# w_in loaded by column groups, index groups first, with the sample's index scores beside the remaining loads and conversions

### What is the reference?

```python
def project(x, pos, norm_g, w_in, q_norm_g, kv_norm_g, w_uq, w_uk):
    h = rmsnorm(x, norm_g)
    z = jnp.einsum('btd,de->bte', h, w_in)          # 1024 -> 2792 columns
    (c_q, c_kv, k_pe, gate_a, q_b, k_b, v_b, q_idx, k_idx, w_idx, gate_b) = jnp.split(z, offs, axis=-1)
    ...
def dsa_attend(k, v, k_idx, pos_k, rel_bias, n_top, q, q_idx, w_idx, pos_q):
    dots = jnp.einsum('bthd,bsd->bths', q_idx, k_idx) * (IDX_DIM ** -0.5)
    score = jnp.einsum('bths,bth->bts', jax.nn.relu(dots), w_idx)
    score = jnp.where(chunk_admissible(pos_q, pos_k)[None], score, -jnp.inf)
    _, sel = lax.top_k(score, n_top)                # 256 keys of a row
    ...                                             # attention over the selected keys
def reference(...):
    # for prompt and sample: project, mla_attend over all keys, dsa_attend over selected keys,
    # combine: gated outputs, one projection w_out, residual; then a final rmsnorm
```

### What was edited?

The 24 pieces of w_in are now 8 row blocks of each of three column sets: first the columns of the groups g3 and g4 (index keys, index queries, k and v), then g0 and g1, then g2 and g5. The first 8 pieces are loaded and converted in the setup; the other 16 become tasks of the plan (`ldw` on SyncE, `cvw` on VectorE and GpSimd), and each projection group waits only for its own set. The tile x of S is loaded third and its normalisation made within the setup. The plan puts hT, g3, g4 and qi of S first, then the scores, with the other projections of S beside them. Staging moves out of the part of `sc` that the first chunks write; the index-key buffers get a home of their own; one more cache buffer `cf[2]` lies outside `sc`, so that the third load of the cache waits no longer for the bisection's end. The padding memsets of VectorE go to GpSimd, other constants (`consts`) and w_uv are loaded later, and a scratch area is cut to make room.

```diff
-    nc = bass.Bass("TRN2", target_bir_lowering=False)
+    nc = bass.Bass("TRN2", target_bir_lowering=False, dynamic_dma_scratch_size=1024)
...
-    cf = [sb("cf%d" % j, [128, 1664], F32)[:] for j in range(2)] + [sc[:, 384:2048], sc[:, 2432:4096]]
+    cf = [sb("cf%d" % j, [128, 1664], F32)[:] for j in range(3)] + [sc[:, 2432:4096]]
+    kif_t = sb("kif", [128, 4, 4, 64], F32)
...
+            if i == S and name in ("g3", "g4", "g0", "g1", "g2", "g5"):
+                prev = {"g3": None, "g4": "g3", "g0": "g4", "g1": "g0", "g2": "g1", "g5": "g2"}[name]
+                if name in ("g0", "g2"):
+                    last = 14 if name == "g0" else 22
+                    out += [("DVE", ("cvw", last)), ("POOL", ("cvw", last + 1))]
...
+        if k == "ldw":
+            return [(cv_engine(s_[1] - 5), ("cvw", s_[1] - 5))] if s_[1] >= 13 else []
+        if k == "cvw":
+            return [("SP", ("ldw", s_[1]))] + ([(cv_engine(s_[1]), ("cvw", s_[1] - 2))] if s_[1] >= 10 else [])
...
     target = {}
-    spread(target, 0.0, 3.0, *one(*[("c", n, S) for n in ("x0", "x1", "x2")]))
-    place_proj(target, S, 3.0, 35.0, None)
+    for en, name in (("ACT", "x0"), ("DVE", "x1"), ("POOL", "x1"), ("DVE", "x2")):
+        finished[(en, ("c", name, S))] = 0.0
+    place_proj(target, S, 0.0, 6.0, None, ("hT", "g3", "g4", "qi"))
+    place_proj(target, S, 34.0, 66.0, None, ("g0", "g1", "g2", "g5", "kT", "ql0", "ql1", "qpe", "qb", "qp"))
     for c in range(9):
-        t0 = 30.0 + 8.0 * c
+        t0 = 6.0 + 8.0 * c
...
-    spread(target, 20.0, 90.0, *one(*[("wout", k) for k in range(8)] + [("bias", 0), ("bias", 1)]))
-    target[("x", 0)] = 20.0
-    target[("load", 0)] = target[("load", 1)] = 120.0
-    spread(target, 90.0, 95.0, *one(*[("c", n, 0) for n in ("x0", "x1", "x2")]))
-    place_bisect(target, S, 100.0, 180.0)
-    place_proj(target, 0, 100.0, 180.0, 1)
+    for k in range(8, 24):
+        target[("ldw", k)] = 1.6 * (k - 8)
+        target[("cvw", k)] = 6.0 + 1.6 * (k - 8)
+    target[("consts",)] = 28.0
+    target[("wuv",)] = 12.0
+    spread(target, 36.0, 76.0, *one(*[("wout", k) for k in range(8)] + [("bias", 0), ("bias", 1)]))
+    target[("x", 0)] = 40.0
+    target[("load", 0)] = 60.0
+    target[("load", 1)] = target[("load", 2)] = 100.0
+    spread(target, 68.0, 73.0, *one(*[("c", n, 0) for n in ("x0", "x1", "x2")]))
+    place_bisect(target, S, 78.0, 158.0)
+    place_proj(target, 0, 78.0, 158.0, 1)
...
         elif name in ("g0", "g1", "g2", "g3", "g4", "g5"):
...
             if i == S:
-                pe.wait_ge(*at("wcomb", 3))
+                last = {"g3": 6, "g4": 6, "g0": 14, "g1": 14, "g2": 22, "g5": 22}[name]
+                pe.wait_ge(*at("cv", last))
+                pe.wait_ge(*at("cv", last + 1))
...
-    WST = [sc[:, 0:1024], sc[:, 1024:2048], sc[:, 2048:3072], sc[:, 3072:4096], cf[0][:, 0:1024], cf[1][:, 0:1024]]
-    W_COLS = [(0, 1024), (1024, 2048), (2048, 2792)]
+    WST = [as_f32(KT[:, 4:8, :, :]), as_f32(KT[:, 8:12, :, :]), XB[1][:], sc[:, 3072:4096], sc[:, 2048:3072], sc[:, 1024:2048]]
+    W_SETS = [[(1440, 1696, 1440, 1.0), (1696, 2208, 1768, 0.125), (2208, 2280, 1696, 1.0)], [(0, 928, 0, 1.0)],
+              [(928, 1440, 928, 0.125), (2280, 2792, 2280, 1.0)]]
...
     def dve_setup(ve):
-        ... wq scaled, wuv, all even pieces converted, ahead of the constants
+        dve_c(ve, "x1", S)
+        ... wq scaled
+        dve_c(ve, "x2", S)
+        for k in range(0, 8, 2):
+            convert_w(ve, k)
...
-        for j in range(3):
-            e.memset(qbT_r[j][64:128, 0:4, :], 0.0)
-            e.memset(qbT_r[j][0:64, 4:8, :], 0.0)
...
     def pool_setup(po):
...
+        e.memset(qiT[:], 0.0)
+        po.wait_ge(*at("cst"))
+        pool_c(po, "x1", S)
+        for home in qbT_r + qpeT_r:
+            last = e.memset(home[:], 0.0)
+        last.then_inc(sig("pool_set", "ppad"), 1)
+        po.wait_ge(*at("smallw"))
+        for k in range(1, 8, 2):
+            convert_w(po, k)
...
     def dve_acc(...):
-            if c == 0:
-                if i == S:
-                    ve.wait_ge(*at("cv", 22))
-                    ve.wait_ge(*at("cv", 23))
+            if i == S and c in (2, 4, 6):
+                for k in {2: (5,), 4: (15, 20), 6: (14, 19)}[c]:
+                    ve.wait_ge(*at("cv", k))
...
     def sp_setup(sp):
...
+        e.dma_start(out=xb("x", S), in_=xs).then_inc(...)
...
+        for k in range(6):
+            sp_ldw(sp, k)
         for n in range(4):
             sp_kif(sp, n)
+        for k in range(6, 8):
+            sp_ldw(sp, k)
...
+    def sp_ldw(sp, k):
+        kc, c0 = k % 8, 0
+        if k >= 6:
+            sp.wait_ge(*at("cv", w_before(k)))
+        for (a, b) in [(1440, 2280)] if k < 8 else [(0, 928)] if k < 16 else [(928, 1440), (2280, 2792)]:
+            sp.e.dma_start(out=WST[w_slot(k)][:, c0:c0 + b - a], in_=d_win[kc * 128:(kc + 1) * 128, a:b]).then_inc(
+                sig("ld_w%d" % w_slot(k), "ld_w", k, by=16), 16)
+            c0 += b - a
...
     def sp_load(sp, n):
-        elif n in (2, 3):
+        elif n == 3:
             sp.wait_ge(*at("mb", S))
```

More of the change, by code:

```diff
@@ L186, in bankb @@
         return bank(j).bitcast(BF16)
-    kif = [cf[0][:, 0:256], cf[0][:, 256:512], cf[0][:, 512:768], cf[0][:, 768:1024]]
-    kif = [k.rearrange("p (a b) -> p a b", a=4) for k in kif]
+    kif = [kif_t[:, j, :, :] for j in range(4)]
     kic = [KT[:, 0:4, :, :].rearrange("p a b c -> p a (b c)"), mb[:, 0:2048].rearrange("p (a b) -> p a b", a=4)]
@@ L354, in after @@
                 C("DVE", "x2", u[1]) if u[0] == "x" else C("SP", "yc", u[1])
+            if n == 1:
+                out.append(("POOL", ("cvw", 23)))
             if n == 2:
@@ L362, in after @@
             p = before(i)
-            for e, n in {"hT": [("DVE", "x2")], "g0": [("ACT", "hT")], "kT": [("DVE", "g0c"), ("POOL", "g0c"), ("POOL", "g3")],
+            for e, n in {"hT": [("DVE", "x2")], ("g3" if i == S else "g0"): [("ACT", "hT")], "kT": [("DVE", "g0c"), ("POOL", "g0c"), ("POOL", "g3")],
                          "ql0": [("DVE", "kT")], "ql1": [("DVE", "kT")], "qpe": [("DVE", "kT")], "qp": [("DVE", "qpe")],
@@ L422, in after @@
                     if en == "SP" and i == S:
-                        C("POOL", "g3", i)
+                        C("POOL", "g3", i), C("POOL", "g0c", i)
             elif name == "g4":
@@ L474, in after @@
                     out.append(("DVE", ("mask", i - 2)))
+                if i == S and h == 0 and c in (4, 6):
+                    out.append(("DVE", ("cvw", 20)) if c == 4 else ("POOL", ("cvw", 19)))
             return out
@@ L537, in after @@
         if k == "load":
-            return [("POOL", ("kidx", 7, 3))] if s_[1] == 0 else [("DVE", ("bias", 1)), ("SP", ("load", 0))]
+            return [("DVE", ("bias", 1))] if s_[1] == 1 else []
+        if k == "ldw":
+            return [(cv_engine(s_[1] - 5), ("cvw", s_[1] - 5))] if s_[1] >= 13 else []
+        if k == "cvw":
+            return [("SP", ("ldw", s_[1]))] + ([(cv_engine(s_[1]), ("cvw", s_[1] - 2))] if s_[1] >= 10 else [])
+        if k == "wuv":
+            return []
+        if k == "consts":
+            return [("SP", ("ldw", 23))]
         raise AssertionError(s_)
@@ L611, in one, with place_proj @@
         return [(s_, 1.0) for s_ in ss]
-    def place_proj(target, i, a, z, nxt):
+    def place_proj(target, i, a, z, nxt, names=("hT", "g0", "g1", "g2", "g3", "g4", "g5", "kT", "ql0", "ql1", "qpe", "qb", "qi", "qp")):
         w = {"hT": 1.5, "kT": 1.5, "ql0": 1.2, "ql1": 1.2, "qpe": 1.0, "qp": 1.0, "qb": 1.0, "qi": 1.0}
-        names = [n for n in ("hT", "g0", "g1", "g2", "g3", "g4", "g5", "kT", "ql0", "ql1", "qpe", "qb", "qi", "qp")
-                 if has_idx(i) or n not in ("g4", "qi")]
+        names = [n for n in names if has_idx(i) or n not in ("g4", "qi")]
         end = sum(w.get(n, 2.4) for n in names) + 2.0
@@ L686, in stream_units @@
                         m = k // 4
-                        out += [("load", 2), ("load", 3)] if m == 0 else []
+                        out += [("load", 3)] if m == 0 else []
                         out.append(("cast", m))
@@ L747, in tk_bank @@
         return bankb((4, 7)[tk_no[s_] % 2])
-    wq = [XB[0][:], XB[1][:]]
+    wq = [cf[0][:, 0:1024], cf[1][:, 0:1024]]
     uqT = mb[0:64, 0:4096].bitcast(F32).rearrange("p (h j) -> p h j", h=8)
@@ L1071, in tensor_program, with w_slot, w_before, convert_w @@
                 pe_sfin(pe, *s_[1:])
-    WST = [sc[:, 0:1024], sc[:, 1024:2048], sc[:, 2048:3072], sc[:, 3072:4096], cf[0][:, 0:1024], cf[1][:, 0:1024]]
-    W_COLS = [(0, 1024), (1024, 2048), (2048, 2792)]
+    as_f32 = lambda ap: ap.rearrange("p a b c -> p (a b c)").bitcast(F32)
+    WST = [as_f32(KT[:, 4:8, :, :]), as_f32(KT[:, 8:12, :, :]), XB[1][:], sc[:, 3072:4096], sc[:, 2048:3072], sc[:, 1024:2048]]
+    W_SETS = [[(1440, 1696, 1440, 1.0), (1696, 2208, 1768, 0.125), (2208, 2280, 1696, 1.0)], [(0, 928, 0, 1.0)],
```

(102 more changed lines are left out.)

21 lines of the change are left out of this document (9 added, 12 removed).

### What does the profiler show before the change?

The page is one execution under the profiler, slowest core; times in us unless marked ns, Lnnn a source line. Parts: engine busy times, 40 slices in busy tenths (PEclk is TensorE's granted clock), DMA queues, the critical chain, the costliest instruction groups (busy, mean ns, idle before and its releaser), DMA issues.

```text
span 1391.2 us, 27776 instructions; the slowest of 8 cores (1386.1 to 1391.2 us)
## 1 busy us (share of the span) xinstructions
PE 997.0 (72%) x7908; PEld 533.4 (38%) x7908; DVE 914.3 (66%) x2200; ACT 980.1 (70%) x1720; POOL 314.4 (23%) x768
## 2 busy tenths in 40 slices
PE   3056640299989977777877878887878787977766
PEld 3032220167765534343434443433334343433332
DVE  1555577633335777877777887878776787777541
ACT  2045757555555767776878888798979999898864
POOL 2373210055421133222122211211121111120100
PEclk9577555599999988998999999999989999999988
DMA  8743110187712111011011010101010101000000
GB/s 222 253 116 93 44 50 0 50 271 198 198 57 75 54 53 54 19 38 51 16 39 49 9 52 1 54 4 51 1 53 2 46 9 46 8 16 1 16 1 16
DMA packets 61716, 83.10 MB, mean 60 GB/s; under 512 B 19200, under 2 KB 39424, under 8 KB 61568
## 3 DMA queue, kind: packets, MB, share of 16 engines
q1 hardware_dynamic: 61568, 81.33, 19.5%
HBM read 68.15 MB, written 13.09 MB: 58 GB/s over the span
## 4 chain that ended last, share of the span: by engine, by line
PE 45%; ACT 17%; issue 16%; DVE 13%; DMA 4%; POOL 2%; SPq 2%; DVEq 1%; ACTq 0%; POOLq 0%
PE psx L780 7%; ACT sb_mb L1647 6%; ACT sb_P L1655 5%; PE psx L874 4%; PE psx L976 4%; ACT sb_rr L1634 3%; PE psx L978 3%; DVE sb_sc L1321 3%; PE psx L1030 3%; PE psx L1023 3%; PE psx L895 2%; DMA sb_cf<-w_in 2%; PE psx L966 2%; PE psx L967 2%; PE psx L1001 2%
## 5 line engine op out<-in xcount | busy, mean ns | idle before, releaser
L1655 ACT ACTIVATE sb_P<-psx 128x512 bf16<-128x512 f32 x676 | 402.0, 604 | 145.3 <-PE psx L952 57.5
L1379 DVE TENSOR_SCALAR_CACHE_REDUCE sb_mb<-sb_sc,sb_bis 128x1664 bf16<-128x1664 f32 (+13 forms) x159 | 243.7, 1533 | 90.5 <-POOL sb_bis L1767 87.1
L1634 ACT ACTIVATE sb_rr<-psx,sb_wabs 128x512 f32<-128x512 f32 (+4 forms) x376 | 240.7, 645 | 50.9 <-DVE sb_sc L1321 24.3
L1321 DVE SCALAR_TENSOR_TENSOR sb_sc<-sb_rr,sb_wsgn,sb_sc 128x512 f32<-128x512 f32 (+4 forms) x329 | 229.2, 697 | 56.9 <-ACT sb_rr L1634 46.9
L1647 ACT ACTIVATE sb_mb<-sb_sc,sb_bis 128x2464 bf16<-128x2464 f32 (+14 forms) x145 | 209.5, 1445 | 38.6 <-DVE sb_bis L1397 30.3
L780 PE MATMUL psx<-sb_w_in_b,sb_hT 128*128 128x512 bf16 (+2 forms) x800 | 180.9, 373 | 15.8 <-ACT sb_hT L1543 3.5
L895 PE MATMUL psx<-sb_KT,sb_qiT 128*128 128x512 bf16 (+3 forms) x304 | 110.5, 365 | 49.9 <-ACT sb_rr L1634 39.0
L1023 PE MATMUL psx<-sb_KA_ckv,sb_P 128*128 128x129 bf16 x1088 | 107.1, 223 | 44.6 <-ACT sb_P L1655 40.9
L1023 PEld LDWEIGHTS psx<-sb_KA_ckv,sb_P 128*128 128x128 bf16 x1088 | 75.3, 99 | 115.8 <-issue 96.1
L1761 POOL TENSOR_TENSOR sb_bis<-sb_bis,sb_wid 128x1 f32<-128x1 f32 x126 | 47.5, 377 | 306.8 <-DVE sb_bis L1397 306.7
L976 PE MATMUL psx<-sb_qbT,sb_KT 128*128 128x512 bf16 x272 | 109.3, 402 | 7.0 <-DVE sb_mb L1406 5.7
(11 more groups left out here) (236 smaller groups left out, 1835.9 us busy)
## 6 DMA issues: line engine op xcount, KB each, us to landing
sb_xb<-xp SPq DMA_DIRECT2D x32, 512.0 KB, 4.9
y_p<-sb_xb SPq DMA_DIRECT2D x16, 512.0 KB, 2.7
sb_sc<-w_in SPq DMA_DIRECT2D x12, 512.0 KB, 7.6
sb_cf<-c_kidx SPq DMA_DIRECT2D x32, 128.0 KB, 2.5
sb_cf<-c_ckv SPq DMA_DIRECT2D x16, 256.0 KB, 3.6
sb_cf<-c_k SPq DMA_DIRECT2D x16, 256.0 KB, 4.0
sb_cf<-c_v SPq DMA_DIRECT2D x16, 256.0 KB, 5.0
sb_sc<-c_ckv SPq DMA_DIRECT2D x16, 256.0 KB, 3.1
```

What stands on the lines that cost most here:

```text
L1321: e.scalar_tensor_tensor(out=dst, in0=rr[no % 2][:, 0:n], scalar=wsgn[:, h:h + 1], in1=dst, op0=ALU.mult, op1=ALU.add).then_inc(sig("dve_i ...
L1379: e.tensor_scalar(out=t["mb"][:, 0:nd], in0=t["sc"][:, 0:nd], scalar1=bis[:, 0:1], scalar2=None, op0=ALU.is_ge, op1=ALU.add, accum_out=bis ...
L1634: e.activation(out=rr[no % 2][:, 0:n], in_=w_bank("dot", key)[:, 0:n], func=AF.Relu, scale=wabs[:, h:h + 1]).then_inc(sig("act_idx", "rr", ...
L1655: e.activation(out=Pt[no % 3][0:f["nk"], :], in_=bank(no % 2)[0:f["nk"], :], func=AF.Exp).then_inc(sig("act_att", "P", no), 1)
```

### How long did it take before?

| | before |
|---|---|
| time, median of 3 (lowest to highest) | 1394.11 us (1391.12 to 1395.1) |
| the profiled execution: its time / span of its slowest core | 1392.77 / 1391.2 us |
| busy, share of the span: PE / PEld / DVE / ACT / POOL | 72% / 38% / 66% / 70% / 23% |
| moved by DMA | 83.10 MB, mean 60 GB/s |

### What was predicted before the run?

The prediction took the kernel up to about 270 us as one chain, from w_in's loads to bisection. 1394 - 48 (earlier scores) + 10 (work beside them) - 1 (third cache load) gave about 1355 us, range 1342 to 1372.

### Did it help?

Change in run time: -1.2%.

| | before | after |
|---|---|---|
| time, median | 1394.11 us (1391.12 to 1395.1, 3 runs) | 1376.82 us (1376.58 to 1377.51, 4 runs) |
| ratio | | 0.9882, 95% interval 0.9862 to 0.9901 |
| span of the slowest core in the profiled execution | 1391.2 us | 1375.3 us |

A fourth run of the kernel before, 1424.96 us, fell into a slower state of the chip and is left out here.

A forecast was written before the change was run, and what follows sets the result against it.

The forecast's parts named there:

- where the kernel is bound: Up to about 270 us: one chain of w_in's loads, constants and normalisation on VectorE, projections, scores, bisection.
- the earlier start: Scores begin after a third of w_in: first accumulation at 42 us, 48 us earlier.
- bisection and all behind it keep their length: From the end of the scores on: bisection, mask and all that follows were expected to last as long as before.
- A gain of 1 us from the third cache load: At the stream's start: having the third cache load in hand gives perhaps 1 us.
- the pace of a chunk without other work: In the scores: a chunk with nothing beside it takes 10.5 us, eight take 84 us.
- the term for work beside the scores: Projections g0, g1, g2, g5 of S and sixteen conversions beside the scores add 10 us: scores last 109 us.
- The mechanism named for the other side: In the scores: key loads wait behind w_in pieces, engines crowd; 17 us chunks give 1400 us; chance of slower 0.04.

The follow-up runs named there:

- keys in hand: The changed kernel with two cache loads behind the last key load, x ahead of the stores, and key casts reading only pieces loaded in the setup: 1369.7 us.

### Why was the prediction wrong?

**The main cause of the measured time.** The scores start 56.6 us earlier, since they need a third of w_in now (median of the cores, 95.5 and 38.8 us), and their first three chunks of 512 keys last 36.4 us longer (46.6 and 83.0 us), as they now share the engines and SyncE's list with the rest of w_in, its conversions, the other projections and loads for later stages. The 20 us that remain reach the start of the attention over the cache whole (19.6 us earlier in the median, 16.9 on the last core), and the kernel ends 17 us earlier, as the slowest core counts.

**Right: where the kernel is bound, and the earlier start.** The prediction took the start as one chain up to about 270 us, and put the first accumulation at 42 us. It came at 39. The gain that it gave to this, 48 us, was too small, as it counted from 90 us, the edge of a window without accumulations; the first one of the kernel before came at 95.5. With this read rightly the same sum gives 1349 us, still farther from the measured time, so this slip made the miss smaller by luck. That bisection and all behind it keep their length held: 82.5 and 83.1 us from the start of the last chunk to the first exp, 1116.1 and 1116.9 us from there to the end. A gain of 1 us from the third cache load, also in the sum, does not show in these two lengths.

**Right: the pace of a chunk without other work.** 10.5 us were forecast, and the casts of two later chunks stand 10.4 us apart (143.66 and 154.06 us).

**Wrong: the term for work beside the scores.** For the projections and conversions that now lie beside the scores the prediction said "I put that at 10 us more", which made 109 us of scores, ending near 151. From the first accumulation to the start of the last chunk (chunk 8, the new keys) it was 131.3 us, where before it was 94.9: not 10 but 36 us more. This one term accounts for the miss. The 10 us had no working behind them; the slowing that was known, of the first half of the scores before, came from a stretch in which all of w_in had landed and the DMA share was 0.44 and then 0.32. After, the stretch from 38 to 70 us has a DMA share of 0.96 (288 GB/s), and every engine's list holds tasks that wait for loads. Stretches after: window and length, then busy time and count of TensorE, its weight loads, VectorE, ScalarE and GpSimd, then the granted clock, the DMA share and GB/s:

```profile
38.00:70.00 32.00, 13.11 (x82) 5.14 (x82) 15.36 (x30) 9.90 (x19) 22.90 (x21) 0.61 0.96 288
70.00:105.00 35.00, 20.99 (x114) 9.87 (x110) 14.28 (x32) 13.03 (x25) 19.27 (x15) 0.63 0.48 143
105.00:127.00 22.00, 16.47 (x90) 6.26 (x90) 10.42 (x15) 11.69 (x21) 4.99 (x9) 0.61 0.41 120
```

Three things were shown to lie in these 36 us:

- Loads that are not wanted yet. SyncE issues its list in order, and two cache loads (eight transfers, 1.66 MB) stood just ahead of the index keys of the second chunk. Moved behind the last key load, with all other lists kept, they gave 5 us (1371.4 against 1376.8 us), and the last chunk started 6.1 us earlier.
- Loads that are wanted, behind SyncE's run of small transfers. From 67.7 to 81.7 us it issued a rotary table (5.08 us alone), five stores and eight copies; index keys and x of the prompt's tile 0 were issued at 81.8 and 82.5 us, and GpSimd and ScalarE each stood 9.45 us, TensorE 8.18 us. None of these loads is the cause by itself, since each list stops at the first that is late: with every cast reading keys that had long landed the time stayed (1375.8 us), with x alone moved ahead of the stores it was 1373.5 us and the last chunk started 3.1 us earlier. Nor do the gains add up: x ahead brought 0.6 us on top of moving the cache loads, and keys in hand 1.8 us more, 8.5 us in all, while GpSimd then waited 7.5 us for w_out. The kernel in which the planner's rule for the cache loads was put back, and through it x and a key load came ahead of the stores and other engines' lists changed, took 1364.8 us, 12 to 13 us less than the changed one, and its last chunk started 12.2 us earlier; which of these changes makes the 3.7 us beyond those 8.5 stays open. The rotary table's load, which the change had moved here out of the setup, was never moved back.
- Engine work that really crowds. With the sixteen conversions beside the scores done twice, the kernel took 8 us more (1384.9 us), and the first chunk grew by 6.3 us. That they cost about as much once as the second time is an estimate, not a measurement.

A fourth is seen in the traces and was not isolated. Before, the first groups of the sample's projections ran ahead of the scores, from 76 to 90 us, at a granted clock of 0.94, near the 2.4 GHz level, with TensorE busy 11.4 of these 14 us. After, the three stretches above show 0.61 to 0.63, so TensorE spends most of them at 1.2 GHz. The same 88 projection matmuls of tile S and tile 0 then took 28.9 us instead of 21.2. The matmul groups up to the end of the scores, before, then after, then with the cache loads and w_out's loads and casts all behind the keys (busy us, mean ns of one):

```profile
L780 PE MATMUL psx<-sb_w_in_b,sb_hT 128*128 128x512 bf16 (+2 forms) x88 | 21.2, 391 | 3.2 <-ACT sb_mb L1624 1.8 <-ACT sb_hT L1543 0.5 <-ACT sb_rr L1634 0.5
```

```profile
L809 PE MATMUL psx<-sb_w_in_b,sb_hT 128*128 128x512 bf16 (+2 forms) x88 | 28.9, 496 | 4.0 <-ACT sb_hT L1573 2.6 <-POOL sb_w_in_b L1122 0.7 <-ACT sb_mb L1654 0.6
```

```profile
L809 PE MATMUL psx<-sb_w_in_b,sb_hT 128*128 128x512 bf16 (+2 forms) x88 | 22.5, 411 | 3.0 <-ACT sb_hT L1573 1.5 <-ACT sb_rr L1664 1.1 <-ACT sb_mb L1654 0.2
```

The prediction's sum had no term for this; it named the low clock only in its way to a slower kernel. How much of the 7.7 us reaches the end stays open, as does the exact split of the 36 us: the parts overlap and do not add up. The third line suggests that the clock moves with the waits and the crowding rather than apart from them: with w_out also behind the keys TensorE's stretch from 70 to 100 us was granted 0.84, the projections were nearly as short as before, and the last chunk started 4.6 us earlier than with the cache loads alone behind the keys. The time stayed within 2 us all the same (1362.9 and 1364.8 us), as the stretch of the bisection, where w_out's casts then lay, grew by 3.3 us. Even in this kernel, the best order tried, the scores took 115.0 us to the start of the last chunk, 20 us more than the 94.9 before: the forecast 10 us were not reached by any order of the loads that was tried.

**The mechanism named for the other side.** The prediction said that index-key loads could wait behind other work in SyncE's list while the engines crowd each other; with each chunk stretched to 17 us the scores would end at 193 us and the time be 1400, and the chance of a slower kernel was put at 0.04. Its sum was wrong: eight chunks of 17 us from 42 us on end at 178 us, not at 193, and that is 11 us earlier than before, a time near 1383. Measured, the eight chunks took 16.4 us each in the mean (131.3 us), nearly the 17 us that were to show a slower kernel, and the kernel was 17 us faster. So the mechanism was at work nearly as strongly as described, in the loads of w_in, the cache and x more than in those of the keys, and it took back a good part of the gain, but not all of it. The fault was in giving it no share in the likeliest case.

### What carries over to other kernels?

Moving work beside loads turns each in-order list into a place where one late load stops everything behind it: before counting the gain, walk through the issuing engine's list and ask of each transfer who needs it and when, and put those that nobody needs yet, and runs of small stores and copies, behind those that feed the critical path. A planner like this one, which gives every load the same delay, sees no cost in issuing early what nobody needs yet. When waits for several loads stand side by side, taking one away can show nothing though it is one of the causes: take them away one on top of the other.

### What did the runs show of the hardware that was not expected?

- A load of 128 KB in rows of 64 bytes held SyncE's queue for 5.08 us (the second rotary table; the first, issued just ahead, 0.44 us), while loads of index keys of 128 KB held it mostly 0.4 to 0.6 us. Why the second table took so long was not tested. The same load took 4.96 us of SyncE in the kernel before, again behind its twin (0.49 us).
- With 0.96 of the DMA engines' time in use, a key load of 128 KB issued at 37.3 us was read only at 46.1 us; the median for such loads over the kernel after is 3.7 us.
- ScalarE kept strictly to the order of its list: it stood 9.45 us, until 87.3 us, at the square of x, while the gate of a projection that TensorE had finished at 78.8 us waited behind it until 89.4 us. The Trainium skill says the same of ScalarE, VectorE and GpSimd in "Perfetto Trace Analysis", section "Tensor Engine Instruction (MATMUL, LD_WEIGHTS)", where it calls them strict FIFO; for ScalarE this trace agrees.
